# The convolution's SiLU as h + h tanh(h): tanh on ScalarE, the product on VectorE, one chunk per slot

### What is the reference?

```python
def ssd_branch(z, xbc, dt_raw, conv_w, conv_b, dt_bias, a_log, d_skip, norm_w, w_out):
    xbc = jax.nn.silu(depthwise_conv(xbc, conv_w, conv_b))      # 5 taps, 4096 channels, 256 tokens
    xs, bs, cs = split_cols(xbc, (D_INNER, G * N, G * N))
    ...
    y_fwd = ssd_scan(xs, dt[:, :, 0], a[0], bs, cs)
    y_bwd = fl(ssd_scan(fl(xs), fl(dt[:, :, 1]), a[1], fl(bs), fl(cs)))
    y = y_fwd + y_bwd + xs * d_skip.astype(jnp.float32).reshape(G, R, 1)
    y = gated_rmsnorm(y.reshape(Bsz, S, D_INNER), z, norm_w)
    return y.astype(z.dtype) @ w_out
```

### What was edited?

SiLU(y) = y / (1 + exp(-y)) equals h + h tanh(h) with h = y/2. VectorE halves the five taps and the bias once, at slot 0 (one instruction on 128x192), so that the convolution gives h. ScalarE's SiLU becomes Tanh, written into a tile that is still free. VectorE then makes (tanh(h) + 1) h for 128x1024 in one instruction per chunk, eight in all, and it is this that counts up the semaphore on which TensorE and GpSimd wait. Chunk c is done in slot 11 + 2c; before, chunks 0 to 7 were done in slots 13, 13, 17, 17, 19, 21, 23 and 25. The transposes of chunks move from slots 14, 15, 18, 19, 20, 22 to 13, 15, 17, 19, 21, 23. ScalarE gets a new wait before it fills the input of chunks 6 and 7, for the product of the chunk two earlier. In slot 13 VectorE makes the softmax's divisor ahead of the taps, and no longer behind them.

```diff
@@ -105,8 +105,8 @@
 FIRST_PARAMS = P + 32
 
 
-TURN_AT = {14: 0, 15: 1, 18: 2, 19: 3, 20: 4, 22: 5}
-SILU_AT = {13: (0, 1), 17: (2, 3), 19: (4,), 21: (5,), 23: (6,), 25: (7,)}
+TURN_AT = {13: 0, 15: 1, 17: 2, 19: 3, 21: 4, 23: 5}
+SLOPE_AT = {11 + 2 * c: c for c in range(8)}
 
 
 STRETCHES = [
@@ -214,6 +214,11 @@
         btok = at("btok", [P, RT, 1024], 133120)
         conv_in = [at(f"conv_in{i}", [P, 4, XROW], 141376 + 8256 * i) for i in range(2)]
         conv_acc = [at(f"conv_acc{i}", [P, 4, TOK], home) for i, home in enumerate((145536, 153792, 133120, 137216))]
+
+        def slope_of(c):
+
+            return bc[:, 4 * (c - 4):4 * (c - 4) + 4, :].rearrange("p (r i) l -> p r (i l)", r=2) if c > 3 \
+                else xtok[:, :, 1536:2048]
 
         def acc_of(c):
 
@@ -303,10 +308,11 @@
         dt_neg, dt_exp, adt_ready, state_scaled = sem("dt_neg"), sem("dt_exp"), sem("adt_ready"), sem("state_scaled")
         negmax_ready, exp_ready, prob_ready, ot_hi_ready = (
             sem("negmax_ready"), sem("exp_ready"), sem("prob_ready"), sem("ot_hi_ready"))
-        conv_tap0, conv_tapped, conv_silu = sem("conv_tap0"), sem("conv_tapped"), sem("conv_silu")
+        conv_tap0, conv_tapped, conv_slope, conv_silu = (
+            sem("conv_tap0"), sem("conv_tapped"), sem("conv_slope"), sem("conv_silu"))
         inverse_ready, ndt_ready = sem("inverse_ready"), sem("ndt_ready")
         decay_scaled, far_ready, x_state_ready = sem("decay_scaled"), sem("far_ready"), sem("x_state_ready")
-        pool_chain = sem("pool_chain")
+        pool_chain, conv_halved = sem("pool_chain"), sem("conv_halved")
         adt_wide_ready, cum_hi_ready, tables_ready, cum_s_ready = (
             sem("adt_wide_ready"), sem("cum_hi_ready"), sem("tables_ready"), sem("cum_s_ready"))
         gated, gsq_ready, gmean_ready, groot_ready, y_normed = (
@@ -1073,12 +1079,15 @@
                     dest = xtok[:, 0, c * 512:c * 512 + 512] if c < 4 else \
                         btok[:, 0, (c - 4) * 512:(c - 4) * 512 + 512]
                     act.activation(dest, ps[:, 4, :], ACT.Copy).then_inc(*drain_of(("turn", c, 0)))
-                for c in SILU_AT.get(s, ()):
+                if s in SLOPE_AT:
+                    c = SLOPE_AT[s]
                     act.wait_ge(conv_tapped, 4 * (c + 1))
+                    if c:
+                        act.wait_ge(conv_silu, c)
                     if c == 4:
                         ready(act, ("a1o", 7))
-                    dest = acc_of(c)[:, :, :] if c < 4 else bc[:, 4 * (c - 4):4 * (c - 4) + 4, :]
-                    act.activation(dest, acc_of(c)[:, :, :], ACT.Silu).then_inc(conv_silu, 1)
+                    act.activation(slope_of(c), acc_of(c)[:, :, :].rearrange("p (r i) l -> p r (i l)", r=2),
+                                   ACT.Tanh).then_inc(conv_slope, 1)
                 if s == 9:
                     ready(act, "sums")
                     act.activation(sums[:, :, :], ps[:, 7, 0:4 * HEADS].rearrange("p (a b) -> p a b", a=4),
@@ -1092,10 +1101,13 @@
                     k = c % 2
                     if c == 0:
                         act.wait_ge(pads_zero, 1)
+                        act.wait_ge(conv_halved, 1)
                     if c >= 2:
                         act.wait_ge(conv_tapped, 4 * (c - 1))
                     if c in (4, 5):
                         ready(act, ("turn", c - 4, 1))
+                    if c in (6, 7):
+                        act.wait_ge(conv_silu, c - 1)
                     for half in range(2):
                         key = ("xbc", c, half)
                         ready(act, key)
@@ -1490,6 +1502,13 @@
                         else:
                             ins.then_inc(conv_tapped, 1)
 
+            def conv_active(c):
+
+                dve.wait_ge(conv_slope, c + 1)
+                acc = acc_of(c)[:, :, :].rearrange("p (r i) l -> p r (i l)", r=2)
+                dve.scalar_tensor_tensor(acc if c < 4 else slope_of(c), slope_of(c), 1.0, acc, ALU.add,
+                                         ALU.mult).then_inc(conv_silu, 1)
+
             def per_head(values, count):
 
                 return values.unsqueeze(2).to_broadcast([P, count, HD])
@@ -1607,6 +1626,9 @@
                 name, form, chunk, part, opens, closes = slots[s]
                 if s == 0:
                     dve.wait_ge(params_landed, 16)
+                    first = PARAM_AT["conv_w"][0]
+                    taps = params[:, first:first + 6 * 32]
+                    dve.tensor_scalar(taps, taps, 0.5, None, ALU.mult).then_inc(conv_halved, 1)
                 if s == S_DT:
                     ready(dve, "dt")
                     dve.tensor_copy(dt_feat[0:64, :], ps[0:64, bank("dt"), 0:TOK]).then_inc(*drain_of("dt"))
@@ -1625,14 +1647,14 @@
                     minus_log_dt()
                 if 0 <= s - 7 < 8:
                     softmax_sink(s - 7)
-                if 0 <= s - 8 < 8 and s not in SILU_AT:
+                if 0 <= s - 8 < 8:
                     softmax_divide(s - 8, logit1, 0, True)
                 if s >= 9 and (s - 9) % 2 == 0 and (s - 9) // 2 < 8:
                     conv_taps((s - 9) // 2, (0, 1))
                 if s >= 10 and (s - 10) % 2 == 0 and (s - 10) // 2 < 8:
                     conv_taps((s - 10) // 2, (2, 3))
-                if 0 <= s - 8 < 8 and s in SILU_AT:
-                    softmax_divide(s - 8, logit1, 0, True)
+                if s in SLOPE_AT:
+                    conv_active(SLOPE_AT[s])
                 if s == 10:
                     emptied(dve, "sums")
                     for i in range(2):
```

### Where does the old version spend its time?

How to read it: one execution, slowest core, us unless ns; L and a number is a source line. 1 busy time by engine, 2 the same in 40 slices (tenths; PEclk the granted TensorE clock), 3 DMA queues, 4 the chain that set the end, 5 groups by cost and what they waited for, 6 DMA issues and landing times.

```text
span 965.6 us, 13941 instructions
## 1 busy us (share of the span) xinstructions
PE 938.2 (97%) x5798; PEld 829.6 (86%) x5798; DVE 638.1 (66%) x842; ACT 514.8 (53%) x666; POOL 62.9 (7%) x74
## 2 busy tenths in 40 slices
PE   5999999989999999999999999999999999999998
PEld 5998799967788888889998888789888899998887
DVE  4678999976678664776665345768565666665433
ACT  6457777666654643465554335655554355554331
POOL 0001120031110000000000000700000000000000
PEclk9999999999999999999999999999999999999999
DMA  7852323552224386435555556763355436445541
GB/s 274 334 176 89 131 93 132 188 181 94 85 87 191 131 303 218 176 126 201 195 179 175 204 188 218 174 218 132 131 182 211 172 133 219 175 175 191 201 174 44
DMA packets 24974, 166.55 MB, mean 172 GB/s; under 512 B 2938, under 2 KB 3066, under 8 KB 6224
## 3 DMA queue, kind: packets, MB, share of 16 engines
q1 hardware_dynamic: 22320, 156.12, 45.7%
q0 software_dynamic: 2592, 9.54, 3.3%
HBM read 164.57 MB, written 1.08 MB: 172 GB/s over the span
## 4 chain that ended last, share of the span: by engine, by line
PE 82%; DVE 12%; ACT 4%; issue 1%; DMA 1%; SPq 0%; ACTq 0%; DVEq 0%
PE ps L369 69%; DVE conv_acc L1483 4%; DVE w_lo L1267 4%; PE ps L399 2%; ACT w_hi L923 2%; PE ps L701 1%; PE ps L630 1%; PE ps L723 1%; DMA raw<-in_w_stream 1%; PE ps L751 1%; PE ps L493 1%; PE ps L645 1%; PE ps L710 1%; DVE logit L1384 1%; PE ps L725 1%
## 5 line engine op out<-in xcount | busy, mean ns | idle before, releaser
L1267 DVE TENSOR_TENSOR w_lo<-raw,w_hi 128x2048 fp32r<-128x2048 f32 x146 | 334.4, 2295 | 210.4 <-ACT w_hi L923 210.4
L923 ACT ACTIVATE w_hi<-raw 128x2048 fp32r<-128x2048 f32 x146 | 277.6, 1906 | 225.7 <-PE ps L369 219.0
L369 PE MATMUL ps<-ht_hi,w_hi 128*128 128x256 f32 (+1 forms) x856 | 244.9, 286 | 0.0
L369 PE MATMUL ps<-ht_lo,w_hi 128*128 128x256 f32 (+1 forms) x856 | 242.2, 283 | 0.0
L369 PE MATMUL ps<-ht_hi,w_lo 128*128 128x256 f32 (+1 forms) x856 | 242.1, 283 | 0.0
L369 PEld LDWEIGHTS ps<-ht_hi,w_hi 128*128 128x128 f32 (+1 forms) x856 | 163.6, 191 | 5.7 <-issue 5.3
L369 PEld LDWEIGHTS ps<-ht_lo,w_hi 128*128 128x128 f32 (+1 forms) x856 | 163.7, 191 | 0.0
L369 PEld LDWEIGHTS ps<-ht_hi,w_lo 128*128 128x128 f32 (+1 forms) x856 | 163.7, 191 | 0.0
L369 PE MATMUL ps<-w_hi,ht_hi 128*128 128x512 f32 (+1 forms) x288 | 113.0, 393 | 1.5 <-DVE w_lo L1267 1.5
L369 PE MATMUL ps<-w_lo,ht_hi 128*128 128x512 f32 (+1 forms) x288 | 110.8, 385 | 0.0
L369 PE MATMUL ps<-w_hi,ht_lo 128*128 128x512 f32 (+1 forms) x288 | 110.7, 385 | 0.0
(11 more groups left out here) (277 smaller groups left out, 1187.7 us busy)
## 6 DMA issues: line engine op xcount, KB each, us to landing
raw<-in_w_stream SPq DMA_DIRECT2D x146, 1024.0 KB, 4.8
bias<-rel_scratch POOLq DMA_DIRECT2D x1, 3072.0 KB, 18.0
bias<-in_rpb POOLq DMA_DIRECT2D x16, 128.0 KB, 4.0
gates<-in_gate_bias POOLq DMA_DIRECT2D x2, 768.0 KB, 5.0
x_first<-in_x_in SPq DMA_DIRECT2D x2, 512.0 KB, 4.0
x<-in_x_in POOLq DMA_DIRECT2D x1, 1024.0 KB, 6.7
g_post<-in_post POOLq DMA_DIRECT2D x2, 512.0 KB, 9.2
out_y<-x SPq DMA_DIRECT2D x4, 256.0 KB, 2.0
```

Of the source, the lines that this page charges most:

```text
L369: ins = pe.matmul(o, still, moving, start=first and n == 0, stop=last and n == 2, skip_group_check=True)
L923: act.activation(split_home(s)[0][:, 0:width(s)], raw[s % RAW_RING][:, 0:width(s)], ACT.Copy).then_inc(hi_ready, 1)
L1267: dve.tensor_tensor(lo[:, 0:width(s)], raw[s % RAW_RING][:, 0:width(s)], hi[:, 0:width(s)].bitcast(F32), ALU.subtract).then_inc(lo_ready, 1)
```

### How long did it take before?

| | before |
|---|---|
| time, median of 3 runs | 968.22 us (968.17 to 968.55) |
| the profiled execution's time / its span | 967.73 us / 965.6 us |
| TensorE matmul busy | 938.2 us (97%) |
| VectorE busy | 638.1 us (66%) |
| ScalarE busy | 514.8 us (53%) |
| GpSimd busy | 62.9 us (7%) |
| chain that ended last | TensorE 82%, VectorE 12%, ScalarE 4% |

### Did it help?

The edit cost 1.2% of the run time.

| | before | after |
|---|---|---|
| time, median of 4 runs | 968.19 us (966.51 to 968.55) | 979.50 us (979.06 to 981.80) |
| ratio to before, 95% interval | | 1.0125 [1.0105, 1.0145] |
| the profiled execution's time / its span | 967.73 / 965.6 us | 981.80 / 979.9 us |
| TensorE matmul busy | 938.2 us | 943.6 us |
| VectorE busy | 638.1 us | 647.4 us |

The kernel is 11.3 us slower by the medians, and 12.1 us by the means (967.86 and 979.97 us). In the profiled execution of after, the first 48 weight products took 8.04 us, and 6.02 us in that of before. So the two traces are compared from a common point behind that stage: the start of the scores that release VectorE at slot 9 (74.58 us before, 76.92 us after).

What follows compares the result with a forecast made beforehand. TensorE bounds the whole program, VectorE the stretch up to slot 25. Last taps about 5.1 us later, 2.4 us more behind them, 1 us given back: stated as about +6.7 us, 974.9 us, range 970.5 to 979.0 us.

Steps and rivals of the forecast that it cites:

- VectorE as what binds from the start of the taps to slot 25: Before slot 25: VectorE sets the time, busy 75.24 of 78.70 us and then 44.70 of 44.80 us.
- 1.22 us for a product: VectorE's queue: each of eight added 128x1024 products takes 1.22 us; the seven before the last taps add 8.6 us.
- behind the last taps 3.5 us come in place of 1.1 us: Slot 25: tanh runs under the 2.27 us split, then the product takes 1.22 us, so 2.4 us more.
- 3.5 us of slack that would take up products: VectorE before slot 25: slack takes up some of 8.6 us, so the last taps end about 5.1 us later.
- 1 us given back behind slot 25: Behind slot 25: some small TensorE waits shrink because weights are further ahead, giving back an estimated 1 us.
- The strongest way to the other side: First stretch: even chunks and slot 13's removed loads free the softmax chain, about 966 us; faster had chance 0.07.
- The table loads were mostly beside the chain: ScalarE: removed loads, 1.28 us each, lie mostly beside the chain; one may return ahead of the last tanh.
- The three predicted terms: Last taps about 5.1 us later, 2.4 us more behind them, 1 us given back behind slot 25.

### Why was the prediction wrong?

**The main cause.** The change puts eight instructions of 1.22 us into VectorE's queue, in a stretch in which this queue sets the time, and TensorE waits at its end. With the eight products alone left out and the new schedule kept, the kernel took 968.13 us, ratio 1.0009 [0.9999, 1.0019] to the kernel before, where the change has 979.50 us and 1.0125 [1.0105, 1.0145].

**What was right.** The prediction named VectorE as what binds from the start of the taps to slot 25, said that the kernel gets slower, and took 1.22 us for a product; the trace has 1.21 to 1.22 us. One behind the other on the queue they cost a little less: the seven ahead of the last taps added 8.03 us of busy time, where 8.6 us were counted. It also said that behind the last taps 3.5 us come in place of 1.1 us, since the last product queues behind a weight split (VectorE's subtraction that makes a low part) of 2.27 us: the traces have 3.36 and 1.11 us. With the product moved ahead of that split it was 2.37 us. Its 974.9 us and its range up to 979.0 us were too low all the same, for two steps.

**The step that failed first: 3.5 us of slack that would take up products.** The prediction counted VectorE's idle time up to slot 25 and let it take up 3.5 of 8.6 us. The last taps ended 7.75 us later, not 5.1 us. VectorE's busy time up to there grew by 8.70 us, and its idle time only fell from 4.38 to 3.43 us. With the products of chunks 0 to 3 left out and the others kept, the kernel took 975.83 us; by the traces, the last three products ahead of slot 25 cost 3.36 us for 3.35 us of work, and the first four 4.33 us for 4.68 us. Little of the idle time could hold work. The waits of VectorE in the kernel before, from slot 9 to slot 25:

```profile
DVE logit L1384 <- PE ps L630: 2.9, 2, 2.4
DVE xtok L1600 <- PE ps L681: 1.5, 1, 1.5
```

The wait of 2.4 us for TensorE's scores ends at 75.78 us, ahead of the first product's slot, so that only its last 0.38 us were among the 3.5 us counted, and these could hold nothing. About 1.2 us more were gaps of at most 0.11 us each between instructions, and such gaps are there after the change too. What was left were 0.5 us for the scores of a later slot and 1.5 us for transposes. With the new schedule and no products, both were gone, and VectorE waited 1.3 us for a copy of ScalarE in their place. The products filled 1.1 us of that, but brought a new wait for scores of 0.80 us. Of the kernel without products:

```profile
DVE cum_lo L1562 <- ACT cum_hi L1132: 1.3, 1, 1.3
```

and of the kernel after:

```profile
DVE logit L1396 <- PE ps L636: 3.2, 2, 2.4
DVE cum_lo L1558 <- ACT cum_hi L1128: 0.2, 1, 0.2
```

The new wait comes in a ring: TensorE waits 1.92 us for VectorE, which is late by its product, and then VectorE waits for TensorE:

```profile
126.01 1.21 DVE L1509 SCALAR_TENSOR_TENSOR conv_acc<-xtok,conv_acc 128x1024 f32<-128x1024 f32 x1
127.14 0.41 DVE L1425 TENSOR_TENSOR ot_lo<-ps,ot_hi 128x256 fp32r<-128x256 f32 x1
127.61 0.79 PE L651 MATMUL ps<-params,logit 128*128 128x128 f32 x4 [1.92 <-DVE ot_lo L1425]
128.33 2.08 PE L636 MATMUL ps<-k_t,q_t 64*128 64x256 f32 x8
130.55 0.48 DVE L1396 CUSTOM_DVE_ANT_0 logit<-ps,bias,params 128x256 f32<-128x256 f32 x1 [0.80 <-PE ps L636]
```

The eight score products took 2.08 us there, and 1.14 us in the same slot before, where the granted clock was 1.00; in after, from the end of the wait of 1.92 us to the end of these products (127.61 to 130.41 us), it was 0.57. So about 1 us in all was taken up, where 3.5 us had been counted: 0.6 us by the new schedule's own extra work, which the next paragraph tells, and 0.34 us by the products.

**A cost that the prediction left out: 0.7 us for taps beside GpSimd.** VectorE's busy time in this stretch is 0.67 us higher even without a single product. The change moves the softmax divisor of slot 13 ahead of the taps, so that GpSimd's product of 2.04 us, which waits for it, now runs beside the taps. Two groups of eight taps of the kernel before, the first beside such a GpSimd product, the second not:

```profile
107.45 4.87 DVE L1483 SCALAR_TENSOR_TENSOR conv_acc<-conv_in,params,conv_acc 128x256 f32<-128x256 f32 x8
...
116.86 3.25 DVE L1483 SCALAR_TENSOR_TENSOR conv_acc<-conv_in,params,conv_acc 128x256 f32<-128x256 f32 x8
```

All taps together went from 61.6 to 63.3 us, and the splits of the whole program from 334.4 to 333.4 us, since before the GpSimd product stood beside a split, which took 3.29 us and not 2.27 us. Beside a GpSimd product of 2.04 us, eight taps took 1.6 us longer.

**The step that failed second: 1 us given back behind slot 25.** In the traces 2 us were lost there: from TensorE's start at slot 25 to the end it was 765.55 us before and 767.51 us after. Nearly all of it lies in the first 9 us. To the end of the first 12 weight products it was 7.16 us before and 9.10 us after, and from there on the two traces keep step, so that no wait of TensorE shrank. The loss has two parts.

The first 1.07 us are GpSimd's mask. It starts when the last chunk is done, and TensorE waits for it before its first decay product: 1.89 us from TensorE's start before, 2.96 us after. The mask took 1.75 us before, beside a weight split of VectorE that was in its last 1.0 us, and 2.83 us after, where such a split had started 0.18 us ahead of it, because the product of the last chunk stands just in front of that split. In all five kernels of this case that have this product the mask took 2.83 us, and in the two without it 1.74 and 1.75 us.

The other 0.87 us are TensorE's clock: 5.27 us before and 6.14 us after for the four decay and 12 weight products. TensorE had stood idle for 6.4 us, and in the 9.2 us behind it the granted clock had a mean of 0.58; before, the wait was 1.1 us and the mean 0.81. With TensorE kept busy through that wait by products that nobody reads, the clock stayed at 1.00 and the same products took 3.92 us, while the mask still took 2.83 us and everything up to slot 25 stayed the same. So behind waits of 0.6, 1.1 and 6.4 us the means were 1.00, 0.81 and 0.58.

**The strongest way to the other side did not come about.** It was that the even spread of the chunks and the table loads taken out would free the softmax chain and make room for the products, for about 966 us. With the spread, the saved loads and no products the kernel took 968.13 us: the spread and the saved loads bring nothing by themselves. The table loads were mostly beside the chain, as the prediction had it: of the three that the change takes out (at 109.25, 113.42 and 146.35 us of the kernel before) only the second, ahead of the exponentials, is in the chain that ended last. In before there is one load ahead of the SiLU of slot 13 and another between this SiLU and the exponentials behind it, and none between the convolution's SiLU of slot 23 and z's SiLU of slot 24 (L1146):

```profile
109.25 1.28 ACT L1081 ACT_TABLE_LOAD   x1
110.55 1.06 ACT L1081 ACTIVATE conv_acc<-conv_acc 128x1024 f32<-128x1024 f32 x1
...
113.42 1.28 ACT L982 ACT_TABLE_LOAD   x1
114.72 0.51 ACT L982 ACTIVATE logit<-logit,soft 128x256 f32<-128x256 f32 x1
...
188.20 1.06 ACT L1081 ACTIVATE bc<-conv_acc 128x1024 f32<-128x1024 f32 x1 [1.22 <-DVE conv_acc L1483]
...
190.97 0.58 ACT L1146 ACTIVATE zg<-ps 128x512 f32<-128x512 f32 x1
```

In after, z's SiLU (L1158) comes behind a tanh, and there it did need the other table, as the prediction said: a load of 1.28 us came back, at 199.44 us, so that the program has 18 loads and not 20. None came back ahead of the last tanh, which the prediction had thought possible; the next one stands ahead of the decay's exponential (L1002):

```profile
196.56 1.06 ACT L1089 ACTIVATE bc<-conv_acc 128x1024 f32<-128x1024 f32 x1
...
199.44 1.28 ACT L1158 ACT_TABLE_LOAD   x1
200.73 1.09 ACT L1158 ACTIVATE zg<-ps 128x512 f32<-128x512 f32 x2
...
209.03 1.06 ACT L1089 ACTIVATE bc<-conv_acc 128x1024 f32<-128x1024 f32 x1 [5.41 <-DVE conv_acc L1495]
...
214.05 1.28 ACT L1002 ACT_TABLE_LOAD   x1
```

The new schedule only limits the harm of the products: with the products put into the kernel before at its own slots, the time was 986.94 us, since most transposes then stand one slot behind their product, and TensorE and VectorE wait for each other in turn.

**The sum.** Up to the last taps 7.75 us (predicted 5.1), which are 8.03 us of products and 0.67 us beside GpSimd, less 0.95 us of idle time; behind them 2.25 us (predicted 2.4); after slot 25 1.96 us (predicted -1): 11.96 us by the traces, 11.3 us by the medians and 12.1 us by the means. The three predicted terms add up to 6.5 us; the prediction wrote 6.7 us. The 0.2 us decide nothing.

### What carries over to other kernels?

Before idle time of the binding engine is counted as slack for new work, look where each wait lies and who ends it: here a wait that ended ahead of the new work and the short gaps between instructions took up nothing, what one wait took up another gave back, so that about 1 us of the 3.5 us counted took up work; in the full queue three products cost 3.36 us for 3.35 us of work. A function that ScalarE evaluates in one pass should not be split between ScalarE and VectorE for the sake of table loads while ScalarE has idle time in that stretch and VectorE has next to none: here ScalarE was busy 90.86 and VectorE 119.98 of 124.36 us, a product cost VectorE 1.22 us, and the loads saved brought nothing. Where TensorE has to wait as long as here (6.4 us), add the slower clock behind the wait to the price (2.2 us here, against a clock that stayed up), and look at which instructions of other engines will start together when the wait ends: here GpSimd's mask took 2.83 us and not 1.75 us.

### What did the runs show of the hardware that had not been expected?

- TensorE's clock behind one wait of 6.4 us cost 2.2 us against a clock that stayed up: 767.51 us from slot 25 to the end, and 765.32 us with TensorE kept busy through the wait. Behind a wait of 1.1 us the clock was low for a part of the time too (a mean of 0.81), so against the kernel before it cost 0.87 us. The first four products behind the wait took 1.22 us, and 0.71 us with the clock kept.
- In after, ScalarE went from SiLU (slot 24, 200.73 us) to tanh (slot 25, 209.03 us) without a table load, and from the softmax's exponentials (the last ahead of the first tanh at 84.36 us) to tanh (95.10 us) too. The loads of the whole program fell from 20 to 18, 1.28 us each.
- Where a GpSimd operation and a VectorE instruction ran at the same time, one of the two took longer, and not always the same: GpSimd's mask took 1.75 us in the kernel before and 2.83 us in the change, where VectorE's weight split starts 0.18 us ahead of it and takes its usual time (2.29 us, 2.27 us elsewhere); eight taps of VectorE took 4.87 us beside a GpSimd product and 3.25 us without one.
